# x arrives in four column chunks that are multiplied one by one with the first weight piece, and the rotary angles are made later

## The diff under test

x is loaded in four transfers of 256 columns: chunk 0 first in the queue, the other three behind the first gate piece. TensorE turns chunk 0, then (in `begin_apart`) multiplies chunk 0 with the gate piece, turns chunk 1, multiplies it, and so on, and only then takes the up piece. The two constants and the positions are loaded at tile 2 of the first feed-forward. The angles are made between the weight pieces of the first layer's rows stage, and the tables are built from them (`turn_tables`) in the second feed-forward of that layer; before, these were at the start and in the first feed-forward. ScalarE's Silu table is asked for at the start. Two buffers move in memory to make room. The diff, without hunks that only move or pass a name:

```diff
@@ -254,7 +253,7 @@
         keys_rstd = view(13700, S)
         keys_gain = view(13956, KD)
         KEYS_AT = ((5252, 6276), (5252, 6276), (18432, 14720), (5252, 6276))
-        key_stage = view(22528, 2, S)
+        KEYS_STAGE = (22528, 22528, 22528, 8324)
         na_raw = view(16384, NA_HEADS * STRIPS, GRID)
         LN_AT = ((14720, 21504), (19456, 20480), (16384, 17408))
         ln_gain, ln_bias = ([view(at[i], D) for at in LN_AT] for i in range(2))
@@ -272,6 +271,7 @@
         vec2 = view(14080, V2_N)
         cos = view(14208, S)
         sin = view(14464, S)
+        pos_i = sin.bitcast(I32)
         c_q = view(14720, 2, S)
         c_kv = view(15232, 1, S)
         k_rope = view(15488, 2, S)
@@ -380,12 +380,14 @@
         def raw_slot(e, src):
             return raw[:, e % RAW, :].rearrange("p (k c) -> p k c", k=src.shape[1])
 
-        def sp_ffn(sp, e0, w_gate, w_up, w_down, between=None):
+        def sp_ffn(sp, e0, w_gate, w_up, w_down, between=None, behind_first=lambda: None):
 
             def tile(j, it=0):
                 c = j * P + it * (2 * P)
                 e = e0 + max(3 * j - 1, 0)
                 sp_load(sp, e, w_gate(c), it)
+                if not j:
+                    behind_first()
                 sp_load(sp, e + 1, w_up(c), it)
                 if j:
                     sp_load(sp, e + 2, w_down((j - 1) * P + it * (2 * P)), it)
@@ -583,6 +585,23 @@
                         if c == KD // 2 - 1:
                             mm.then_inc(sem("piece_used"), 1)
 
+            def begin_apart():
+
+
+                for i in range(TOGETHER):
+                    pe.wait_ge(sem("split_low"), e0 + i + 1)
+                    w = piece(e0 + i)
+                    for c in range(KD // 2):
+                        if i == 0:
+                            if c:
+                                turn(c)
+
+                            pe.wait_ge(sem("in_ready"), chunk + c + 1)
+                        for k in (2 * c, 2 * c + 1):
+                            mm = three(ps[:, FIRST_BANK, i * S:(i + 1) * S], at2(w, ALL, k, ALL),
+                                       at2(given, ALL, k, ALL), k == 0 and i == 0, k == KD - 1, skip_group_check=True)
+                    mm.then_inc(sem("piece_used"), 1)
+
             def gate_up(j, it=0):
                 for i in range(2):
                     e = e0 + 3 * j - 1 + i
@@ -627,7 +646,10 @@
                                           stop=(t == HALF - 1), skip_group_check=True)
                 mm.then_inc(sem("spread_ready"), 1)
 
-            begin()
+            if turn is None:
+                begin()
+            else:
+                begin_apart()
             if fold is not None:
                 spread()
             gate_up(1)
@@ -2095,17 +2118,27 @@
                 enter1(l)
                 layer_begin(pe, l)
                 if l == 0:
-                    for b in range(4):
+                    def open_bank(b):
                         for d in range(2):
                             mm = nc.tensor.matmul(ps[:, b, d * S:(d + 1) * S], ones[:, 0:P], ones[:, :], start=(d == 0),
                                                   stop=(d == 1), skip_group_check=True)
-                    mm.then_inc(sem("opened"), 1)
-                    pe.wait_ge(ident_here, 16)
-                    pe.wait_ge(x_here, 16)
-                    pe_turn(pe, 0, x_tok, BY_COLUMNS, waits=False)
+                        return mm
+
+                    def turn_chunk(c):
+                        if c:
+                            pe.wait_ge(x_here, (KD // 2 - 1) * 16)
+                        for t in range(HALF):
+                            turn_tiles(x_tok, t, (2 * c, 2 * c + 1), TURN_BANK)
+
+                    open_bank(0)
+                    open_bank(1)
+                    pe.wait_ge(ident_here, 2 * 16)
+                    turn_chunk(0)
+                    open_bank(2)
+                    open_bank(3).then_inc(sem("opened"), 1)
                 else:
                     pe_ln_turn_keys(pe, 0, 0)
-                pe_ffn(pe, 0, E1_FFN1, C1_FFN1, seeds=2 * l, key=0 if l else None)
+                pe_ffn(pe, 0, E1_FFN1, C1_FFN1, seeds=2 * l, key=0 if l else None, turn=None if l else turn_chunk)
                 if l:
                     pe_ln_turn_keys(pe, 1, 1)
                 else:
@@ -2227,24 +2260,28 @@
         @block.scalar
         def _(act):
 
-            act.wait_ge(sem("angle_ready"), 1)
-            nc.scalar.activation(sin, sq[:, 2, :], ACT.Sin).then_inc(sem("rope_sin"), 1)
-            nc.scalar.activation(sq[:, 3, :], sq[:, 2, :], ACT.Abs).then_inc(sem("rope_sin"), 1)
-            act.wait_ge(sem("angle_ready"), 2)
-            nc.scalar.activation(cos, sq[:, 4, :], ACT.Sin).then_inc(sem("rope_sin"), 1)
+            def act_angles(part):
+
+                act.wait_ge(sem("angle_ready"), part + 1)
+                if part == 0:
+                    nc.scalar.activation(sin, sq[:, 2, :], ACT.Sin).then_inc(sem("rope_sin"), 1)
+                    nc.scalar.activation(sq[:, 3, :], sq[:, 2, :], ACT.Abs).then_inc(sem("rope_sin"), 1)
+                else:
+                    nc.scalar.activation(cos, sq[:, 4, :], ACT.Sin).then_inc(sem("rope_sin"), 1)
+
             act.wait_ge(ones_set, 1)
-            act.wait_ge(x_here, 16)
+            act_silu_table(act)
             for l in range(LAYERS):
                 enter1(l)
                 layer_begin(act, l)
                 if l == 0:
                     act_turn(act, 0, C1_FFN1, chunks=(0,))
                     act_split(act, 0)
+                    act_turn(act, 0, C1_FFN1, chunks=(1, 2, 3))
                     act_split(act, 1)
-                    act_turn(act, 0, C1_FFN1, chunks=(1, 2))
                     act_split(act, 2)
-                    act_turn(act, 0, C1_FFN1, chunks=(3,))
-                    act_silu_table(act)
+                    act.wait_ge(ident_here, 2 * 16)
+                    act.wait_ge(x_here, (KD // 2 - 1) * 16)
                     act_seed(act, 0)
                 else:
                     act_ln_turn(act, 0, ln_col(l - 1, 2, 0), ln_col(l - 1, 2, 1), keys=True)
@@ -2308,6 +2345,8 @@
                     act_split(act, e + SPLIT)
                     if l == 0 and e < E1_OUT + KD // 2:
                         act_memory_gain(act, e - E1_OUT)
+                    elif l == 0 and e < E1_OUT + KD // 2 + 2:
+                        act_angles(e - E1_OUT - KD // 2)
                 act_ln(act, 1, "eps_ln")
                 act_ln_turn(act, 2, ln_col(l, 1, 0), ln_col(l, 1, 1), keys=l > 0)
                 act_split(act, E1_FFN2 + SPLIT - 1)
@@ -2440,37 +2479,38 @@
             nc.vector.memset(ones[:, :], 1.0).then_inc(ones_set, 1)
             dve.wait_ge(ones_set, 1)
 
-            steps = Steps(dve, "rope_step")
-            dve.wait_ge(positions_mem_here, 16)
-            dve.wait_ge(rope_here, 16)
-            steps.link(nc.vector.tensor_scalar(sq[:, 0, :], pos_i, cst("inv_freq", 1), None, ALU.mult))
-            steps.link(nc.vector.tensor_scalar(sq[:, 1, :], sq[:, 0, :], 1.0 / (2 * PI), ROUND, ALU.mult, ALU.add))
-            steps.link(nc.vector.tensor_scalar(sq[:, 1, :], sq[:, 1, :], ROUND, None, ALU.subtract))
-            for part in (TURN1, TURN2, TURN3):
-                steps.link(nc.vector.scalar_tensor_tensor(sq[:, 0, :], sq[:, 1, :], -part, sq[:, 0, :], ALU.mult, ALU.add))
-            nc.vector.tensor_scalar(sq[:, 2, :], sq[:, 0, :], 3.1415925, -3.1415925, ALU.min, ALU.max)\
-                .then_inc(sem("angle_ready"), 1)
-
-            dve.wait_ge(sem("rope_sin"), 2)
-            nc.vector.tensor_scalar(sq[:, 4, :], sq[:, 3, :], -1.0, PI / 2, ALU.mult, ALU.add)\
-                .then_inc(sem("angle_ready"), 1)
-            dve.wait_ge(sem("rope_sin"), 3)
-            nc.vector.tensor_scalar(sin, sin, cst("rope_sign", 1), None, ALU.mult).then_inc(rope_set, 1)
-            dve.wait_ge(rope_set, 1)
-            dve.wait_ge(x_here, 16)
-            steps = Steps(dve, "vector_step")
-
-            def clear_pads():
-                nc.vector.memset(pool_in[:, :, :], 0.0).then_inc(sem("pool_pads"), 1)
-                steps.link(nc.vector.memset(conv_z[:, :, :], 0.0))
-
-            def first_begin():
-                clear_pads()
+            def angles():
+                steps = Steps(dve, "rope_step")
+                dve.wait_ge(positions_mem_here, 16)
+                dve.wait_ge(rope_here, 16)
+                steps.link(nc.vector.tensor_scalar(sq[:, 0, :], pos_i, cst("inv_freq", 1), None, ALU.mult))
+                steps.link(nc.vector.tensor_scalar(sq[:, 1, :], sq[:, 0, :], 1.0 / (2 * PI), ROUND, ALU.mult, ALU.add))
+                steps.link(nc.vector.tensor_scalar(sq[:, 1, :], sq[:, 1, :], ROUND, None, ALU.subtract))
+                for part in (TURN1, TURN2, TURN3):
+                    steps.link(nc.vector.scalar_tensor_tensor(sq[:, 0, :], sq[:, 1, :], -part, sq[:, 0, :], ALU.mult, ALU.add))
```

(73 more changed lines are left out.)

## What the kernel has to compute

```python
def swiglu(x, w_gate, w_up, w_down):
    return (jax.nn.silu(x @ w_gate) * (x @ w_up)) @ w_down

for l in range(DEPTH):
    x = layer_norm(ALPHA * x + 0.5 * swiglu(x, ffn1_w_gate[l], ffn1_w_up[l], ffn1_w_down[l]), ln_g[l, 0], ln_b[l, 0])
    proj = x @ w_in[l]
    ...
    x = layer_norm(ALPHA * x + y, ln_g[l, 1], ln_b[l, 1])
    x = layer_norm(ALPHA * x + 0.5 * swiglu(x, ffn2_w_gate[l], ffn2_w_up[l], ffn2_w_down[l]), ln_g[l, 2], ln_b[l, 2])

def _rope(t, cos, sin):      # second kind only; cos, sin of positions * inverse frequencies
    t1, t2 = jnp.split(t, 2, axis=-1)
    return jnp.concatenate([t1 * cos - t2 * sin, t1 * sin + t2 * cos], axis=-1)
```

## Where the time went without the edit

| what | value |
|---|---|
| median of 3 runs | 2650.12 us (2647.91 to 2652.83) |
| the profiled execution | 2650.66 us, span 2648.9 us |
| TensorE busy | 2602.4 us (98%) |
| VectorE, ScalarE busy | 68%, 52% |
| mean of a split of a piece, ScalarE (L843), VectorE (L1077) | 1.06 us, 1.22 us |
| rotary angles on VectorE, L2446 to L2451 | 5.74 to 8.45 us |
| first product of the first weight piece | starts at 13.37 us |
| a load of a ScalarE function table (L2231, L884) | 1.28 us each |
| table multiply L2458; table copies L2470 to L2472 | 0.35 us; six of 0.27 to 0.29 us |
| x: issue to landing, from 1.65 us | 7.2 us |
| TensorE's granted clock, 0 to 60 us | 1.00 |

### Its profile

One profiled execution on the slowest core, in us unless ns is written; L12 is line 12 of the kernel. 1 busy time (PEld: TensorE's weight loads), 2 busy tenths in 40 slices (PEclk: granted clock), 3 DMA queues, 4 the chain that ended last, 5 costly groups with the idle time before them and its releaser, 6 DMA issues.

```text
span 2648.9 us, 46842 instructions
## 1 busy us (share of the span) xinstructions
PE 2602.4 (98%) x18348; PEld 2294.0 (87%) x18348; DVE 1804.1 (68%) x2923; ACT 1379.7 (52%) x2182; POOL 218.7 (8%) x95
## 2 busy tenths in 40 slices
PE   9999999999999999999999999999999999999998
PEld 7889788888978888889999888888888999988887
DVE  6667766766767677775842766777775953475777
ACT  5456644544565445456633555445446642455544
POOL 0000000000000000005234000000003422300000
PEclk9999999999999999999999999999999999999999
DMA  8875566677556656664423555665674422564564
GB/s 258 234 213 169 152 190 190 189 226 201 159 163 180 190 173 188 190 200 120 120 74 103 194 156 157 189 190 179 190 215 125 134 82 58 176 205 137 169 190 134
DMA packets 614822, 447.78 MB, mean 169 GB/s; under 512 B 28480, under 2 KB 573920, under 8 KB 613920
## 3 DMA queue, kind: packets, MB, share of 16 engines
q1 hardware_dynamic: 614688, 445.90, 56.9%
HBM read 443.75 MB, written 2.10 MB: 168 GB/s over the span
## 4 chain that ended last, share of the span: by engine, by line
PE 89%; DVE 7%; ACT 1%; issue 1%; DMA 0%; POOL 0%; DVEq 0%; SPq 0%; ACTq 0%
PE ps L599 23%; PE ps L602 11%; PE ps L413 8%; PE ps L429 7%; PE ps L430 7%; PE ps L431 7%; PE ps L414 7%; PE ps L415 7%; DVE w_lo L1077 2%; PE ps L1903 1%; PE ps L494 1%; PE ps L1893 1%; PE ps L790 1%; PE ps L1864 1%; PE ps L828 1%
## 5 line engine op out<-in xcount | busy, mean ns | idle before, releaser
L1077 DVE TENSOR_TENSOR w_lo<-raw,w_hi 128x1024 fp32r<-128x1024 f32 x692 | 846.0, 1224 | 383.2 <-ACT w_hi L843 381.9
L843 ACT ACTIVATE w_hi<-raw 128x1024 fp32r<-128x1024 f32 x788 | 831.7, 1056 | 444.4 <-PE ps L431 223.2
L599 PE MATMUL ps<-in_both,w_hi 128*128 128x512 f32 x2688 | 843.4, 395 | 2.8 <-DVE w_lo L1077 2.8
L602 PEld LDWEIGHTS ps<-in_both,w_lo 128*128 128x128 f32 x2688 | 504.9, 188 | 117.7
L602 PE MATMUL ps<-in_both,w_lo 128*128 128x256 f32 x2688 | 528.1, 278 | 0.0
L413 PE MATMUL ps<-in_both,w_hi 128*128 128x256 f32 x1568 | 458.3, 292 | 17.5 <-DVE in_both L1148 6.4
L414 PE MATMUL ps<-in_both,w_hi 128*128 128x256 f32 x1568 | 444.7, 284 | 0.0
L415 PE MATMUL ps<-in_both,w_lo 128*128 128x256 f32 x1568 | 444.7, 284 | 0.0
L599 PEld LDWEIGHTS ps<-in_both,w_hi 128*128 128x128 f32 x2688 | 421.0, 189 | 16.6 <-DVE w_lo L1077 4.3
L896 ACT ACTIVATE work<-ps 128x256 f32<-128x256 f32 x336 | 129.6, 386 | 526.2 <-PE ps L602 526.2
L1077 POOL TENSOR_TENSOR w_lo<-raw,w_hi 128x1024 fp32r<-128x1024 f32 x90 | 218.2, 2432 | 2058.5 <-ACT w_hi L843 2058.5
(11 more groups left out here) (367 smaller groups left out, 2871.2 us busy)
## 6 DMA issues: line engine op xcount, KB each, us to landing
raw<-in_w_ffn_in SPq DMA_DIRECT2D x176, 512.0 KB, 3.8
raw<-in_w_mix SPq DMA_DIRECT2D x108, 512.0 KB, 3.8
raw<-in_ffn_w_gate SPq DMA_DIRECT2D x88, 512.0 KB, 4.0
raw<-in_ffn_w_up SPq DMA_DIRECT2D x88, 512.0 KB, 3.8
raw<-in_ffn_w_down SPq DMA_DIRECT2D x88, 512.0 KB, 4.1
raw<-in_w_ffn_out SPq DMA_DIRECT2D x88, 512.0 KB, 4.1
raw<-in_w_in SPq DMA_DIRECT2D x40, 512.0 KB, 3.7
raw<-in_w_out SPq DMA_DIRECT2D x32, 512.0 KB, 3.7
```

The lines of the kernel that those rows point to most:

```text
L599: nc.tensor.matmul(bank.rearrange("p (a t) -> p a t", a=2), hi[:, k, :], in_both[:, k, :, :], start=(k == 0), stop=False, skip_group_check ...
L602: mm = nc.tensor.matmul(bank[:, 0:S], lo[:, k, :], in_hi[:, k, :], start=False, stop=(k == KD - 1), skip_group_check=True)
L843: nc.scalar.activation(w_hi[:, e % SPLIT, :], raw[:, e % RAW, :], ACT.Copy).then_inc(sem("split_high"), 1)
L1077: eng.tensor_tensor(w_lo[:, e % SPLIT, :], raw[:, e % RAW, :], w_hi[:, e % SPLIT, :].bitcast(F32), ALU.subtract)\
```

## Timing with the edit

Change in run time: +0.27%.

The changed kernel takes 2656.4 us (median of 10 runs, 2652.96 to 2660.08) against 2648.97 us (10 runs, 2647.01 to 2652.83) of the kernel before: ratio 1.0027, 95% interval 1.0017 to 1.0037, which is 7 us slower (5 to 10). It lies inside the forecast range, 1.1 us over the forecast of 2655.3; that forecast was worked out from 2650.12 us, and beside the 2648.97 measured here the medians differ by 7.4 us, where 5.3 had been forecast. The profiled execution took 2653.85 us.

A forecast was written before the change was run, and what follows sets the result against it. The prediction took TensorE, busy 98% of the span, as the bound, so time it loses comes out at the end. From 2650.12 us, 3.4 - 0.3 + 2.1 + 0.1 = plus 5.3 gave 2655.3 us, range 2651.5 to 2659.

The forecast's parts named there:

- The first product: Head of the program: TensorE's first product was to come at about 10.1 us, against 13.37 before.
- A chunk takes a whole round: Head: each later chunk's transposes, ScalarE, VectorE, handovers and products run serially, 3.0 us each; three chunks take 9.0.
- 0.74 us from a chunk's transposes to ScalarE's start: Head: part of each chunk's serial round, estimated from 9.12 to 10.12 for six transposes.
- the forecast 23.6: Head: piece 1's products begin at about 20.7 and end at 23.6 us, 3.4 later than 20.22.
- The copies leave the first feed-forward: First feed-forward: the table copies leave, and with them TensorE's wait at 29.02; minus 0.3 us.
- The tables go to a worse place: Layer 0's second feed-forward: table work on VectorE right ahead of the low part that releases TensorE; plus 2.1 us.
- The angles in the rows stage: Rows stage: VectorE's angle chain (2.7) and ScalarE's table load (1.28) fit into two weight pieces' lead; plus 0.1 us.

## Review

### Why the prediction was right, and which terms were mis-sized

The kernel became 7 us slower (ratio 1.0027, 1.0017 to 1.0037), and the main cause is the order of TensorE's work in the new first stage: it transposes a chunk of x, waits until ScalarE and VectorE have split it, multiplies it, and only then transposes the next. With that one loop undone, so that the transposes of chunks 1 to 3 run together, and everything else of the change kept, the first product of the next step comes at 18.12 us instead of 26.75 and the kernel takes 2651.37 us, 0.9997 (0.9988 to 1.0006) of the 2651.5 us that the kernel before took beside it.

- **The first product comes 3 us sooner, and it does not help.** The prediction put it at about 10.1; it came at 10.05, against 13.37 before. The transfers did what they were moved for.
- **A chunk takes a whole round.** The prediction priced the round of transposes, ScalarE, VectorE and products at 3.0 us. At the full clock it was 2.8 (TensorE's transposes at 10.73, 13.55 and 16.39 in the kernel whose waits were filled with products of ones). One term was read too long: 0.74 us from a chunk's transposes to ScalarE's start was taken from the kernel before, where ScalarE was still making the cosine until 9.99; in the changed kernel it was 0.64 (10.86 to 11.50). With the full clock the stage ended at 22.95 instead of the forecast 23.6, 2.7 us later than before and not 3.4.
- **What the prediction left out: the clock.** It had all of this at the full clock, which the rows of before showed (1.00 up to 60 us). In the changed kernel TensorE waits 2.66 us for the first piece and 1.41 us for each chunk, and the granted clock went to its lower level, 1.2 GHz, from about 12.2 to 25.8 us; four transposes then took 1.05 instead of 0.60 and a round 3.9 instead of 2.8. With products of ones in the waits, nothing else changed, the clock stayed at 1.00 and the stage ended at 22.95 instead of 26.75: 3.8 us. The Trainium skill, "TensorE: Matmul & The Clock Gate", section "What's actually happening", says that the lower state is the default and that activity releases it. These traces agree as far as they go: the clock fell in the kernel whose TensorE waited and stayed at 1.00 in the one whose waits were filled. The kernel before had waits of 1.74 and 2.28 us in its head and kept 1.00, so that there are waits does not settle alone whether it falls.
- **The copies leave the first feed-forward.** The forecast was minus 0.3; 0.6 came back between 27 and 67 us (6.5 us late at the end of the stage, 5.9 late at a low part that VectorE starts at 66.69 in the kernel before).
- **The tables go to a worse place.** The prediction said plus 2.1, the seven VectorE operations right ahead of a low part that TensorE already waited for. That wait grew from 0.18 to 2.49 us, plus 2.3: the seven operations last 2.0 together, and with the gaps between them they take from 325.99 to 328.29. With this half of the change alone, the late angles and tables, the wait was 2.5 too, and the kernel took 1.0007 (0.9998 to 1.0016) of the time before. In three of the four traces with late tables the clock also fell for a few us behind this wait, and the loss came to 3.8 us.
- **The angles in the rows stage are free.** The forecast was plus 0.1; TensorE's waits there did not change, and the kernel was 5.9 us late ahead of them and 6.0 behind.

Sum of what the changed kernel's trace shows, at the low part that starts at 326.42 us before: plus 5.9 in the head, plus 2.3 at the tables, 8.3 with roundings; forecast 5.3; timed 7 (5 to 10). The prediction was right in its direction and in its mechanism. Its size was near in part by luck. In the trace it was 3.0 us short: the 3.8 us of the lower clock were missing, the tables took 0.2 more, and against that the end of the serial stage was put 0.7 too late and the gain of the copies 0.3 too small. The medians of the timed runs move by as much from one set of runs to another: the kernel before took 2648.97 us beside the changed kernel and 2651.5 beside the experiments, and against the latter the changed kernel would be 4.9 us slower.

What stays open: how often the clock falls in the head of the changed kernel. It fell in the one execution that was profiled, whose mean granted clock was 0.997, and none of the ten timed ones had more, while the kernel before and the one with the transposes together reach 0.998 and the one with the waits filled 0.999. That fits a fall in the head of each, and does not show it. The ten range over 7 us, the slower the lower their mean granted clock (0.993 in the slowest). With the waits filled the range was as wide (2651.04 to 2658.33), its median was only 0.5 us below that of the changed kernel, and the kernel before ranged over as much beside the experiments (2647.06 to 2654.34), so the head is not the only source.

### What to carry to other kernels

Cutting a load into chunks shortened the head here only once TensorE worked ahead of the other engines: the next chunks' transposes have to stand ahead of the products that wait for this chunk's split, or the latency of ScalarE and VectorE is paid once for each chunk (2.8 us a round here). When a change gives a busy TensorE new waits of 1 to 3 us, work out what follows at the lower clock too, as a second case. And work moved off one start-up stage should not land ahead of an instruction that another engine is already waiting for: look for the row with the wait first.

### What the runs showed of the hardware

- Waits as short as 2.66 and 1.41 us, with 0.8 us of products and 0.6 of transposes between them, were followed by 13 us of TensorE at 1.2 GHz (granted clock 0.51 from 13 to 26 us), although it was busy for 10.17 of those 13 us. With waits of 1.49 and 0.54 us in the head and dense work behind them (transposes together) the clock stayed at 1.00.
- The longest wait does not tell it alone. In the head the clock fell behind 3.25 us (late angles alone, with TensorE busy for 12.90 of the next 13 us) and stayed at 1.00 behind 2.28 (kernel before); at 758 us of the kernel before it fell behind waits of 1.2 and 1.0 us, and in the changed kernel it stayed at 1.00 behind the same waits.
- Short falls of the clock occur in all but one of the traces far from any change. Over the same work, from 326.42 to 2635.21 us in the kernel before, that kernel has five and the changed kernel none, and the kernel before takes 5.2 us longer for it: by estimate about 1 us for each.
